# A mixture-of-experts block kernel: another visiting order of the experts, ranks from two of four row tiles, half tiles in the final sum, weight chunks issued behind the first gather

## The diff under test

It visits the experts in another order: after expert 0 the ranks go to places so that rank 0 (the fewest tokens) has the last place, 31, and rank 1 has place 1, rank 2 place 3 and so on, with the large ones in the even places as before. The ranks are taken from the counts of two row tiles instead of three, and the work on them moves ahead of the norm of tile 3 on VectorE and ahead of `router(2)` on TensorE. Chunks 14 and 15 of the weights, and those up to 20, are issued after the first gather has landed (`xs_loaded`). The final sum runs in six pieces, the first and the last tile in column halves. The load of the `x1` rows keeps its wait and its place. Some semaphores are merged; these renamings are left out below.

```diff
@@ -53,6 +53,8 @@
 AH = GW // P
 THR = S // BLK
 FIXED = 1
+FINAL = ((0, slice(0, 512)), (0, slice(512, 1024)), (1, slice(0, 1024)), (2, slice(0, 1024)),
+         (3, slice(0, 512)), (3, slice(512, 1024)))
 EPS = 1e-6
 LAMBDA_INIT = 0.8 - 0.6 * math.exp(0.0)
 C1, C2 = 6.28125, 0.0019350051879882812
@@ -65,6 +67,7 @@
 SLOTS_KIB = (132, 140, 64, 72, 32, 40, 0, 8, 16, 24, 172, 180, 80, 88, 156, 164, 96, 104, 112, 48, 56, 148, 120)
 SLOTS = len(SLOTS_KIB)
 UNUSED = 4096.0
+assert all((E * CPE - 1 - i) % SLOTS not in (16, 17) for i in range(CPE))
 SBUF0 = 16512
@@ -455,14 +458,15 @@
             sp.wait_ge(s["x1_ready"], NT)
             sp.wait_ge(s["blocks_ready"], 1)
             expert = sp.value_load(eat[0:1, 1:2], min_val=0, max_val=E - 1)
-            for n in range(12, 16):
+            for n in range(12, 14):
                 chunk(n, expert)
             sp.wait_ge(s["h2_tr"], NT)
             sp.wait_ge(s["h2_ready"], NT)
             sp.wait_ge(s["x1_stored"], 16 * NT)
             for k in range(2):
                 sp.wait_ge(s[f"h2_stored{k}"], 32)
-            for n in range(16, 21):
+            sp.wait_ge(s["xs_loaded"], 16)
+            for n in range(14, 21):
                 chunk(n, expert)
             sp.wait_ge(s["blocks_ready"], 2)
             for n in range(21, SLOTS):
@@ -476,20 +480,20 @@
                 sp.wait_ge(s["w_used"], last_block * CPE + (c + 1))
                 chunk(n, expert)
 
-            last_block = sp.value_load(nbi[0:1, 2 * E - 2:2 * E - 1], min_val=0, max_val=MAXB - 1)
-            sp.wait_ge(s["w_used"], last_block * CPE + CPE)
+            before_last = sp.value_load(nbi[0:1, 2 * E - 2:2 * E - 1], min_val=0, max_val=MAXB - 1)
+            sp.wait_ge(s["w_used"], before_last * CPE + CPE)
             sp.dma_start(fx1[:], dram["x1_rows"].rearrange("(t p) n -> p t n", p=P)).then_inc(s["fin_rows0"], 16)
             n_blocks = sp.value_load(nbi[0:1, E - 1:E], min_val=1, max_val=MAXB)
             sp.wait_ge(s["y2_stored"], n_blocks * 16 + 16)
-            for t in range(NT):
-                sp.dma_start(fing[:, TOPK * t:TOPK * t + TOPK, :].rearrange("p k d -> p (k d)"),
-                             dram["ys_rows"][t * P * TOPK:(t + 1) * P * TOPK, :]
-                             .rearrange("(p k) d -> p (k d)", k=TOPK)).then_inc(s[f"fin_g{t}" if t else "fin_rows0"], 16)
-            for t in range(NT):
-                sp.wait_ge(s["fin_done"], t + 1)
+            for i, (t, cols) in enumerate(FINAL):
+                sp.dma_start(fing[:, TOPK * t:TOPK * t + TOPK, cols],
+                             dram["ys_rows"][t * P * TOPK:(t + 1) * P * TOPK, cols]
+                             .rearrange("(p k) d -> p k d", k=TOPK)).then_inc(s[f"fin_rows{i}"], 16)
+            for i, (t, cols) in enumerate(FINAL):
+                sp.wait_ge(s["fin_done"], i + 1)
                 for k in range(2):
-                    sp.dma_start(ov[2 * t + k], facc[64 * k:64 * k + 64, t, :]).then_inc(s["fin_stored"], 16)
-            sp.wait_ge(s["fin_stored"], 32 * NT)
+                    sp.dma_start(ov[2 * t + k][:, cols], facc[64 * k:64 * k + 64, t, cols]).then_inc(s["fin_stored"], 16)
+            sp.wait_ge(s["fin_stored"], 32 * len(FINAL))
 
 
         @block.gpsimd
@@ -1248,13 +1252,15 @@
             def order_positions():
 
                 dve.wait_ge(s["part_mm"], 1)
-                ch.free(dve.scalar_tensor_tensor(COL(0), bank[7][0:E, 7 * E:7 * E + 1], float(E), pm[0:E, 0:1], ALU.mult, ALU.subtract))
-                ch(dve.scalar_tensor_tensor(keyr[:], bank[7][0:E, 6 * E:7 * E], float(E), iotaE[0:E, :], ALU.mult, ALU.subtract))
+                ch.free(dve.scalar_tensor_tensor(COL(0), bank[3][0:E, E:E + 1], float(E), pm[0:E, 0:1], ALU.mult, ALU.subtract))
+                ch(dve.scalar_tensor_tensor(keyr[:], bank[3][0:E, 0:E], float(E), iotaE[0:E, :], ALU.mult, ALU.subtract))
                 ch(dve.tensor_scalar(cmpc[:], keyr[:], COL(0), None, ALU.is_lt))
                 ch(dve.tensor_reduce(COL(1), cmpc[:, FIXED:E], AX.X, ALU.add))
-                ch.free(dve.tensor_scalar(COL(2), COL(1), 2.0, float(FIXED), ALU.mult, ALU.add))
+                ch.free(dve.tensor_scalar(COL(2), COL(1), 2.0, FIXED - 2.0, ALU.mult, ALU.add))
                 ch(dve.tensor_scalar(COL(3), COL(1), -2.0, 2.0 * E - 1.0 - FIXED, ALU.mult, ALU.add))
                 ch(tt(COL(4), COL(2), COL(3), ALU.min))
+                ch(dve.tensor_scalar(COL(9), COL(4), float(FIXED), E - FIXED + 1.0, ALU.is_lt, ALU.mult))
+                ch(tt(COL(4), COL(4), COL(9), ALU.add))
                 ch(dve.tensor_copy(col[0:FIXED, 4:5], pm[0:FIXED, 0:1]))
                 dve.tensor_copy(posB[:], COL(4).to_broadcast([E, E])).then_inc(s["route_in"], 1)
                 dve.tensor_scalar(ordm[:], iotaE[0:E, :], COL(4), None, ALU.is_equal).then_inc(s["route_in"], 1)
@@ -1318,20 +1324,20 @@
             mix_rows(3)
             norm_rows(2)
             choose(1)
+            order_positions()
             norm_rows(3)
             choose(2)
-            order_positions()
+            list_experts()
             choose(3)
-            list_experts()
-
-            dve.wait_ge(s["pos_mm"], 1)
+
+            dve.wait_ge(s["part_mm"], 4)
             ch(dve.tensor_copy(COL(5), bank[2][0:E, 0:1]))
             ch(dve.tensor_scalar(cmpt[:], thr[0:E, :], COL(5), None, ALU.is_lt))
             ch(dve.tensor_reduce(COL(6), cmpt[:], AX.X, ALU.add))
             ch(dve.tensor_scalar(COL(7), COL(6), 1.0, None, ALU.max))
             dve.tensor_copy(nbB[:], COL(7).to_broadcast([E, P])).then_inc(s["route_in"], 1)
 
-            dve.wait_ge(s["pos_mm"], 2)
+            dve.wait_ge(s["part_mm"], 5)
             ch(dve.tensor_copy(COL(8), bank[0][0:E, E:E + 1]))
             dve.tensor_scalar(endB[:], COL(7).to_broadcast([E, P]), COL(8), None, ALU.add).then_inc(s["route_in"], 1)
             ch(dve.tensor_copy(rt[:, 0, :], bank[0][:, 0:E]))
@@ -1433,18 +1439,15 @@
             ch(dve.tensor_reduce(gs[:, 0:NT], gat[:], AX.X, ALU.add))
             ch(dve.reciprocal(gs[:, NT:2 * NT], gs[:, 0:NT]))
             ch(tt(gat[:], gat[:], bc(gs[:, NT:2 * NT], 2, TOPK, [P, NT, TOPK]), ALU.mult))
-            dve.wait_ge(s["fin_rows0"], 32)
-            for t in range(NT):
-                if t:
-                    dve.wait_ge(s[f"fin_g{t}"], 16)
-                o = facc[:, t]
-                ch(dve.scalar_tensor_tensor(o, fing[:, TOPK * t], gat[:, t, 0:1], fx1[:, t], ALU.mult, ALU.add))
+            for i, (t, cols) in enumerate(FINAL):
+                dve.wait_ge(s[f"fin_rows{i}"], 16 if i else 32)
+                o = facc[:, t, cols]
+                ch(dve.scalar_tensor_tensor(o, fing[:, TOPK * t, cols], gat[:, t, 0:1], fx1[:, t, cols], ALU.mult, ALU.add))
                 for k in range(1, TOPK):
-                    last = dve.scalar_tensor_tensor(o, fing[:, TOPK * t + k], gat[:, t, k:k + 1], o, ALU.mult, ALU.add)
+                    last = dve.scalar_tensor_tensor(o, fing[:, TOPK * t + k, cols], gat[:, t, k:k + 1], o, ALU.mult, ALU.add)
                     if k < TOPK - 1:
                         ch(last)
                 last.then_inc(s["fin_done"], 1)
-
 
         @block.tensor
         def _(pe):
@@ -1769,34 +1772,34 @@
             h2_turn(1)
             router(1)
             h2_turn(2)
+            pe.wait_ge(s["route_in"], 2)
+            pe.wait_ge(s["x1_ready"], NT)
+            for q in range(2):
+                mm(bank[3][0:E, 0:E], onb[:, 0:E], mask[:, q, :], start=(q == 0), stop=(q == 1))
+            for q in range(2):
+                last = mm(bank[3][0:E, E:E + 1], mask[:, q, :], onb[:, 0:1], start=(q == 0), stop=(q == 1))
+            last.then_inc(s["part_mm"], 1)
             router(2)
+            pe.wait_ge(s["route_in"], 3)
+            mm(bank[0][0:E, 0:E], posB[:], ident[0:E, 0:E], start=True, stop=True).then_inc(s["part_mm"], 1)
+            pe.wait_ge(s["route_in"], 4)
+            mm(bank[1][:, 0:E], eB[:], ordm[:], start=True, stop=True).then_inc(s["part_mm"], 1)
             h2_turn(3)
-            pe.wait_ge(s["route_in"], NT - 1)
+            router(3)
+
             pe.wait_ge(s["m_sq"], NT)
-            for q in range(NT - 1):
-                mm(bank[7][0:E, 6 * E:7 * E], onb[:, 0:E], mask[:, q, :], start=(q == 0), stop=(q == NT - 2))
-            for q in range(NT - 1):
-                last = mm(bank[7][0:E, 7 * E:7 * E + 1], mask[:, q, :], onb[:, 0:1], start=(q == 0), stop=(q == NT - 2))
-            last.then_inc(s["part_mm"], 1)
-            router(3)
-
-            pe.wait_ge(s["route_in"], NT)
-            mm(bank[0][0:E, 0:E], posB[:], ident[0:E, 0:E], start=True, stop=True).then_inc(s["part_mm"], 1)
-            pe.wait_ge(s["route_in"], NT + 1)
-            mm(bank[1][:, 0:E], eB[:], ordm[:], start=True, stop=True).then_inc(s["part_mm"], 1)
-
             pe.wait_ge(s["route_in"], NT + 2)
             for q in range(NT):
```

(26 more changed lines are left out.)

## The computation

```python
# D_MODEL 1024, SEQ 512, N_EXPERTS 32, TOP_K 4, D_FF 1024, one layer, float32
h2 = rms_norm(x, norm2_w) * (1.0 + sc2) + sh2           # after attention, S5 and w_out
x = x + g2 * moe(h2, router_w, router_b, mlp1_w, mlp1_b, mlp2_w, mlp2_b)

def expert_ffn(xb, w1, b1, w2, b2):
    z = xb @ w1 + b1
    x_glu = jnp.minimum(z[..., ::2], SWIGLU_LIMIT)
    x_lin = jnp.clip(z[..., 1::2], -SWIGLU_LIMIT, SWIGLU_LIMIT)
    act = x_glu * jax.nn.sigmoid(SWIGLU_ALPHA * x_glu) * (x_lin + 1.0)
    return act @ w2 + b2

def moe(h, router_w, router_b, mlp1_w, mlp1_b, mlp2_w, mlp2_b):
    logits = (ht @ router_w + router_b).astype(jnp.float32)      # ht: 512 tokens
    top_vals, top_idx = lax.top_k(logits, TOP_K)
    gates = jax.nn.softmax(top_vals, axis=-1)
    ...                       # rows sorted by expert, each expert's rows padded to blocks
    out = jnp.zeros((T, D), h.dtype).at[sorted_tok].add(y * gate)
```

## The kernel as it stood

| | before |
|---|---|
| median of 3 runs (lowest, highest) | 1709.55 us (1708.52, 1715.56) |
| the profiled execution's own time | 1705.34 us |
| its span in the trace | 1703.6 us |
| mean granted TensorE clock | 0.923 |
| PE / PEld / DVE / ACT / POOL busy | 86% / 49% / 45% / 18% / 31% |
| DMA moved, mean rate | 493.23 MB, 290 GB/s |
| chain that ended last | PE 55%, DMA 21%, SP's queue 16%, DVE 4% |

### One profiled run, no edit

The page is one execution under the profiler, slowest core; times in us unless marked ns, Lnnn a source line. Parts: engine busy times, 40 slices in busy tenths (PEclk is TensorE's granted clock), DMA queues, the critical chain, the costliest instruction groups (busy, mean ns, idle before and its releaser), DMA issues.

```text
span 1703.6 us, 48771 instructions
## 1 busy us (share of the span) xinstructions
PE 1471.5 (86%) x19909; PEld 836.2 (49%) x19909; DVE 768.0 (45%) x1872; ACT 303.8 (18%) x844; POOL 532.7 (31%) x535
## 2 busy tenths in 40 slices
PE   4899998989859899998999999899898798797590
PEld 2366555565435455555555455554454354354240
DVE  4857466743554344343444343443343343342235
ACT  4222275532201111111111110110011010010000
POOL 3075998217013232232223222222221221221120
PEclk9997999989869999999999999999899798898885
DMA  9442134882773932949797999999999999999976
GB/s 275 159 50 50 62 75 102 289 250 66 316 271 130 408 130 90 408 159 394 266 409 268 408 367 380 395 371 407 408 408 409 408 408 408 408 408 408 407 302 247
DMA packets 139107, 493.23 MB, mean 290 GB/s; under 512 B 17680, under 2 KB 22080, under 8 KB 134944
## 3 DMA queue, kind: packets, MB, share of 16 engines
q1 hardware_dynamic: 128976, 469.60, 73.3%
q0 software_dynamic: 8416, 16.98, 2.8%
q10 hardware_dynamic: 1616, 5.25, 0.8%
HBM read 474.18 MB, written 17.84 MB: 289 GB/s over the span
## 4 chain that ended last, share of the span: by engine, by line
PE 55%; DMA 21%; SPq 16%; DVE 4%; issue 2%; ACT 2%; ACTq 0%; POOLq 0%; DVEq 0%; POOL 0%
PE bank L1827 31%; DMA w_ring<-mlp_w 16%; SPq L438 15%; PE bank L1531 5%; PE bank L1694 3%; DMA ada_slab<-ada_w 2%; PE bank L1619 2%; DMA ada_half<-ada_w 2%; PE bank L1523 2%; PE bank L1846 1%; PE bank L1819 1%; PE bank L1628 1%; PE bank L1807 1%; DMA xs<-h_rows,row_idx 1%; DVE final_acc L1443 1%
## 5 line engine op out<-in xcount | busy, mean ns | idle before, releaser
L1827 PE MATMUL bank<-w_ring,xs_T 128*32 128x256 f32 x10240 | 613.9, 392 | 48.4 <-DMA w_ring<-mlp_w 47.9
L1827 PEld LDWEIGHTS bank<-w_ring,xs_T 128*32 128x32 f32 x10240 | 330.5, 113 | 294.5 <-DMA w_ring<-mlp_w 77.2
L660 POOL DMA_INDIRECT xs<-h_rows,row_idx x82 | 189.2, 2307 | 775.4 <-DVE row_idx L1372 736.7
L1827 PE MATMUL bank<-w_ring,act_T 128*32 128x256 f32 x5120 | 336.7, 401 | 60.2 <-DMA w_ring<-mlp_w 59.7
L1827 PEld LDWEIGHTS bank<-w_ring,act_T 128*32 128x32 f32 x5120 | 153.5, 113 | 176.9 <-DMA w_ring<-mlp_w 58.9
L1390 DVE TENSOR_SCALAR glu<-bank 128x128 f32<-128x128 f32 x160 | 46.7, 292 | 378.7 <-PE bank L1827 378.7
L958 DVE TENSOR_TENSOR slot_onehot<-iota_slots,slots 128x2048 bf16<-128x2048 f32 x83 | 189.4, 2281 | 0.0
L933 ACT ACTIVATE sigmoid<-glu 128x128 f32<-128x128 f32 x160 | 48.9, 305 | 535.6 <-DVE glu L1390 535.6
L937 ACT ACTIVATE act_T<-bank 128x128 f32<-128x128 f32 x160 | 44.4, 278 | 494.8 <-PE bank L1846 494.8
L681 POOL DMA_INDIRECT ys_rows<-y_rows_sb,row_idx x80 | 82.1, 1027 | 145.8 <-DVE y_rows_sb L958 141.8
L1367 DVE TENSOR_REDUCE row_idx_f<-bank 128x1 f32<-128x3 f32 x82 | 13.2, 161 | 221.3 <-PE bank L1807 221.3
(11 more groups left out here) (351 smaller groups left out, 1534.7 us busy)
## 6 DMA issues: line engine op xcount, KB each, us to landing
w_ring<-mlp_w SPq DMA_DIRECT2D x384, 1024.0 KB, 19.0
ada_half<-ada_w SPq DMA_DIRECT2D x16, 1024.0 KB, 6.7
dense_ring<-w_in SPq DMA_DIRECT2D x4, 2048.0 KB, 13.9
final_rows<-ys_rows SPq DMA_DIRECT2D x4, 2048.0 KB, 14.6
dense_ring<-ada_w SPq DMA_DIRECT2D x3, 2048.0 KB, 29.2
x_all<-x SPq DMA_DIRECT2D x2, 1024.0 KB, 14.1
ada_slab<-ada_w SPq DMA_DIRECT2D x1, 2048.0 KB, 40.9
state_ir<-state_ri SPq DMA_DIRECT2D x4, 512.0 KB, 5.3
```

The source lines that it names most:

```text
L660: pool.indirect_dma_start(out=xs[:], out_offset=None, in_=h2_v, in_offset=bass.IndirectOffsetOnAxis(ap=idx[:, 0:1], axis=0), bounds_check= ...
L1827: last = mm(bk[BLK * j:BLK * j + BLK, 0:ZW], x(h0 + i), w[:, i, ZW * j:ZW * j + ZW], start=False, stop=(stop and i == 1))
```

## A guess before measuring

The loop was taken as bound by TensorE early and by the weight stream at 408 GB/s later. The terms -12.2 - 2.5 - 2 + 4 summed to -12.7 us, so 1697 us, range 1689 to 1706.

## Timing with the edit

Run time went down by 1.1%.

| | before | after |
|---|---|---|
| median (lowest, highest) | 1709.03 us (1705.35, 1715.56), 4 runs | 1687.82 us (1685.5, 1697.61), 4 runs |
| ratio, 95% interval | | 0.9892 (0.9852, 0.9932) |
| profiled execution's own time, its span | 1705.34, 1703.6 us | 1687.38, 1685.3 us |
| mean granted TensorE clock | 0.923 | 0.932 |
| mask of tile 0 starts (ahead of all changed code) | 456.84 us | 454.64 us |

The forecast was 1697 us, range 1689 to 1706. The table already places the gain: 3.8 us are there at the first scatter, of which 2.2 us were there before any changed line ran, and between block 73 and block 80 the lead grows from 2.8 to 18.4 us.

The account below looks back on a forecast made before the run.

Parts of the forecast that it names:

- TensorE sets the pace early, the weight stream late: Expert loop: TensorE paces it early, one block per 12.25 us; later the weight stream does, at 408 GB/s.
- One block less in the tail, -12.2 us: End of the expert loop: if the smallest expert has one block, the last expert's second block leaves the tail, -12.2 us.
- Small experts moved forward, +4 us: TensorE-paced part of the loop: a two-block small expert replacing a one-block one loses time; taken as +4 us.
- The price of 6.5 us per such expert: After a large expert: four back-to-back blocks take 49 us against about 42.5 to the next large one's final chunk.
- The final sum in halves, -2.5 us: Final sum: half the first load arrives 2.6 us sooner and the last half tile needs less work, -2.5 us.
- The start, -2 us net: First gather: holding chunks 14 on gives about 4 us, ranking before the fourth tile's norm costs about 2.

Follow-up runs that it names:

- the second comparison: The whole change measured once more against the kernel before, on the same chip as the places alone: 1688.11 against 1704.18 us, ratio 0.9884 (0.9835, 0.9933).

## Review

### Why the prediction was right, and which steps of it missed

The main cause of the 21 us (16 in the second comparison) is the last expert. Its weights arrive at the end of a stream that fills the DMA engines, and before the change it had two blocks, so that a whole block was computed after the last chunk had landed. The change puts an expert with few tokens last, which has one block. From TensorE's first matmul on the last chunk to the last scatter (the store of the last block's rows) it was 17.8 us before; with the experts' places put back and the rest of the change kept, 18.9; in the five kernels with the new places 3.3 to 3.4. The last chunk itself came into use 1190.6 to 1193.8 us after the router's mask of the first tile in all seven, so nearly all that differs is behind it. With only the places put back the time returned to 0.9983 of the kernel before; with only the places changed it was 0.9900, and the whole change in the same comparison 0.9884.

The forecast, 1697 us, had the sign and this cause right. The median came out at 1687.8 us, about 1 us under the lower end of the range of 1689 to 1706. That it came so near is in part luck: two terms of the sum, -2.5 us for a final sum in halves and +4 us for small experts moved forward, are both zero, and they nearly cancel.

Step by step:

- **TensorE sets the pace early, the weight stream late: right.** Chunks are back to back at 408 GB/s from about 1150 us on in both traces. A two-block expert put at place 1 delayed the nine-block one by 4.3 us and the end by 5.9 us, so a delay of TensorE early on is passed on to the stream and stays.
- **One block less in the tail, -12.2 us: right in mechanism, too small.** The block's repetition time of 12.25 us was taken as the whole; measured, the tail shrank by 14.4 to 15.6 us. In the trace before, the last expert's first block was scattered 3.4 us after the last chunk had landed, just as the only block is in the changed kernel, and the second block 14.4 us later. It takes longer than 12.25 us because the first block's last two chunks come late: from its row-index product TensorE took 4.7 us to the end of these two (16 matmuls in 1.93 us, a wait of 0.34, 16 more in 1.85, at a mean granted clock of 0.53, near the lower level of 1.2 GHz, after it had stood waiting between chunks), where a block with its weights in place takes 2.5. With one block they cost nothing. A block ends by way of the row-index product, a gather for a later block and a copy on GpSimd, 6.2 us from product to scatter in both kernels, and the two chunks' matmuls run beside it. In four of the five kernels with the new places the last 16 matmuls were slow too (1.75 to 1.94 us; 1.07 in the fifth), and the scatter came as early as in the fifth.
- **Small experts moved forward, +4 us: the step that failed.** It supposed that somewhere in the TensorE-paced part a one-block expert gives way to a two-block one. All small experts at places 1 to 27 have a single block, before and after, so nothing changes there. The trace before had shown it: the spacing of the scatters tells every expert's number of blocks. The price of 6.5 us per such expert was right in kind: with a two-block expert put at place 1 the nine-block one was 4.3 us late, and the last scatter 5.9.
- **The final sum in halves, -2.5 us: failed, it is 0.** The span from the last scatter to the end was 35.17 us before, 35.26 after, and 35.11 with whole tiles put back into the changed kernel. The first sum does start 2.2 us sooner, but the four steps of a half tile take 3.0 us where the four of a whole tile take 5.2, and tile 1's sum waits 1.3 us for its load; it starts 15.5 us after the last scatter with either. At the other end the sum of tile 3 ends about 1 us later and the stores behind it are about 1 us shorter. The Trainium skill, VectorE: DVE Perf Modes, section "The TRN2 errata — SBUF-src ops pay a fixed extra latency per instruction", says that operations that read SBUF are slower than specified by a fixed cost per instruction and not by a constant factor. The trace agrees in that it shows such a fixed part: 0.75 us for 512 columns and 1.28 for 1024, which on a straight line is 0.22 us that halving does not halve.
- **The start, -2 us net: right at its place, not found at the end.** The first gather took 4.3 us instead of 7.9 to 8.0 from issue to use, and the ranking moved ahead of tile 3's norm cost 1 us (from tile 0's mask to tile 3's mask 23.3 to 23.7 against 22.7 us). The second gather, now behind the held chunks, gave part of it back (8.1 to 9.5 us from issue to use against 7.6 to 8.4). The first scatter came 58.0 to 59.5 us after tile 0's mask in five runs that hold the chunks back, and 60.8 to 61.2 in three that do not. With small experts in rising order, it still stands at the fifth scatter (107.0 to 108.4 us against 109.8 to 110.3) and can no longer be told from the runs' spread at the 53rd (750.6 to 753.9 against 750.2 to 754.0), nor at the last among the kernels with the new places (1194.0 to 1197.2 against 1195.1 and 1196.9). Whether it is truly used up on the way or hidden is open.

So the sum's parts were -12.2, -2.5, -2 and +4. Measured they were -14.4 to -15.6, 0, -1.6 to -3.0 at the first scatter with nothing resolved at the end, and 0. The two profiled runs are 18.3 us apart in span: 2.2 us lie ahead of the first changed instruction, 1.7 in the last chunk's landing after that, which is within the spread of the runs, and 14.4 behind the last chunk. The 21 us of the first comparison's medians hold more than that by the spread of the runs; the second gave 16.1 us, inside the first interval.

### What to carry to other kernels

When a stream of weights ends a kernel, what counts is the computing left behind its last piece: order the work so that the group with the least computing per byte comes last. What a unit costs at the end is not its repetition time, so measure from the last piece's landing. Before pricing a reordering, write down the sizes in the order of both kernels, from the spacing of one instruction that runs once per unit; two sequences that are equal up to the last three places, as here, need no further argument. And cutting the first part of a final pass into halves gains nothing when the part behind it still waits for its own load.

### What the runs showed that was not expected

The first gather on GpSimd's queue took 7.9 to 8.0 us from issue to use with the weights' queue filled, instead of 4.3 to 4.4 (three traces against five), and the second, behind weight chunks in all eight, 7.6 to 9.5. In the three traces the chunks issued around the first gather needed 17 to 20 us from issue to landing (medians): the gather did not wait behind all of them. The Trainium skill, DMA: Bandwidth & Descriptors, section "Queues, rings and completion order", says that each DMA engine takes packets from its queues in turn; that fits the shorter wait, though no run here tells it from other ways of sharing.

The mask of tile 0, ahead of all changed code, started anywhere from 454.6 to 462.0 us in eight traces of nearly the same program. Differences of 2 us between kernels could only be read stage by stage, from a mark just ahead of the changed code.
